# The even mixer's middle and finish in one block, with its kernel tables on four column groups and copied through device memory

**Trace summary.** How to read it: one execution, slowest core, us unless ns; L and a number is a source line. 1 busy time by engine, 2 the same in 40 slices (tenths; PEclk the granted TensorE clock), 3 DMA queues, 4 the chain that set the end, 5 groups by cost and what they waited for, 6 DMA issues and landing times. The chain is left out here.

```text
span 2049.4 us, 26562 instructions
## 1 busy us (share of the span) xinstructions
PE 1968.8 (96%) x8558; PEld 991.7 (48%) x8558; DVE 755.3 (37%) x1954; ACT 399.2 (19%) x890; POOL 392.9 (19%) x384
## 2 busy tenths in 40 slices
PE   8998999999999999998999999999999999999997
PEld 4563554444444444444447666454444444444443
DVE  4852352222222222237441775352222222222237
ACT  3103021111111111111001676021111111111110
POOL 0001101111111111100110898300111111111100
PEclk9978999999999999998999999999999999999999
DMA  7235956999999999977520000965999999999976
GB/s 241 46 65 172 422 205 241 400 408 410 404 402 390 400 406 389 406 312 308 142 82 1 2 2 2 396 266 196 390 402 409 412 410 397 397 407 408 388 320 284
DMA packets 118513, 601.53 MB, mean 294 GB/s; under 512 B 39244, under 2 KB 42828, under 8 KB 80176
## 3 DMA queue, kind: packets, MB, share of 16 engines
q1 hardware_dynamic: 90800, 534.68, 66.1%
q0 software_dynamic: 27648, 65.99, 8.2%
HBM read 539.76 MB, written 91.23 MB: 308 GB/s over the span
## 5 line engine op out<-in xcount | busy, mean ns | idle before, releaser
L479 PE MATMUL moe_bank<-moe_weights,moe_xgT 128*128 128x512 f32 x1024 | 458.8, 601 | 18.7 <-DMA moe_weights<-in_ex_weights 18.4
L479 PEld LDWEIGHTS moe_bank<-moe_weights,moe_xgT 128*128 128x128 f32 x1024 | 190.5, 191 | 236.8 <-issue 217.1
L838 DVE TENSOR_TENSOR moe_hid<-moe_sil,moe_bank 128x256 f32<-128x256 f32 x98 | 41.3, 422 | 664.1 <-ACT moe_sil L701 664.1
L349 POOL DMA_INDIRECT y<-moe_xy,moe_rows x94 | 95.0, 1011 | 921.6 <-DVE moe_idx L818 558.4
L512 PE MATMUL moe_bank<-moe_weights,moe_hidT 128*128 128x512 f32 x512 | 230.5, 593 | 0.0
L482 PE MATMUL moe_bank<-wide,moe_xgT 128*64 128x512 f32 x512 | 226.6, 595 | 0.0
L482 PE MATMUL moe_bank<-moe_weights,moe_xgT 128*64 128x512 f32 x512 | 226.6, 595 | 0.0
L701 ACT ACTIVATE moe_sil<-moe_bank 128x256 f32<-128x256 f32 x98 | 37.7, 384 | 662.6 <-PE moe_bank L479 461.2
L846 DVE TENSOR_SCALAR moe_xy<-moe_bank,moe_sgate 128x512 f32<-128x512 f32 x98 | 73.6, 751 | 208.1 <-PE moe_bank L512 138.5
L334 POOL DMA_INDIRECT moe_xy<-h,moe_idx x98 | 100.2, 1023 | 254.5 <-issue 196.5
L512 PEld LDWEIGHTS moe_bank<-moe_weights,moe_hidT 128*128 128x128 f32 x512 | 92.5, 191 | 93.4 <-issue 93.4
(11 more groups left out here) (393 smaller groups left out, 2506.6 us busy)
## 6 DMA issues: line engine op xcount, KB each, us to landing
moe_weights<-in_ex_weights SPq DMA_DIRECT2D x96, 2048.0 KB, 19.8
moe_weights<-in_ex_weights SPq DMA_DIRECT2D x96, 1024.0 KB, 18.3
wide<-in_ex_weights SPq DMA_DIRECT2D x34, 2048.0 KB, 23.7
wide<-in_ex_weights SPq DMA_DIRECT2D x34, 1024.0 KB, 15.3
y<-moe_xy SPq DMA_DIRECT2D x8, 4096.0 KB, 26.4
moe_weights<-y SPq DMA_DIRECT2D x16, 1024.0 KB, 19.1
wide<-y SPq DMA_DIRECT2D x8, 1024.0 KB, 14.3
odd_win<-in_od_w_in_heads SPq DMA_DIRECT2D x1, 4288.0 KB, 20.9
```

The lines of the kernel that those rows point to most:

```text
L349: pool.indirect_dma_start(out=y_dram[:, :], out_offset=IndirectOffsetOnAxis(ap=rows[k][:, 0:1], axis=0), in_=y[k], in_offset=None, bounds_ ...
L479: mm = pe.matmul(bG[:, :], xgT[:, n, :], wgu[j][:, :, n, :], start=(n == 0), stop=(n == KC - 1))
```

**Starting point.**

| what | us |
|---|---|
| time, median of 3 runs (lowest to highest) | 2056.84 (2055.05 to 2058.27) |
| the profiled execution's own time | 2051.19 |
| its span in the profile | 2049.4 |
| TensorE busy | 1968.8 (96%) |
| VectorE busy | 755.3 (37%) |
| ScalarE busy | 399.2 (19%) |
| GpSimd busy | 392.9 (19%) |

**Reference program.**

```python
y = (jnp.einsum('blgp,ghp->blgh', x_re, c_re) - jnp.einsum('blgp,ghp->blgh', x_im, c_im) + d_skip * u)
y = jax.nn.gelu(y.reshape(bsz, seq, D_S5))
y_a = y * jax.nn.sigmoid(y @ w_glu + b_glu)

h = val * jax.nn.sigmoid(gate)
h = lax.conv_general_dilated(h, cv_w[:, None, :], (1,), [(CONV_WIDTH - 1, 0)], ...,
                             feature_group_count=D_CONV) + cv_b
y_b = jax.nn.silu(layer_norm(h, ln_g, ln_b))

mix = jnp.concatenate([y_a, y_b], axis=-1) @ w_out
h = layer_norm(ALPHA * h + mix, ln1_g[layer], ln1_b[layer])
h = layer_norm(ALPHA * h + moe(h, ...), ln2_g[layer], ln2_b[layer])     # 64 experts, 8 per token
```

**Change tried.** The second and the third block become one. The three convolution tiles run first, one after the other; then come the products of the first half of the groups, the mean of the norm, the products of the second half, the variance, and the gated product, which is accumulated in two parts (from the first two and the last two tiles of `gl`). The eviction of the second half's result moves from ScalarE to VectorE. The tables' product writes four groups of 32 partitions side by side instead of one, and its eviction has 128 x 128 elements instead of 32 x 512. The tables, and the convolution's gated inputs, go to device memory and are read back from there: 8 transfers instead of 16 for `toep`, and one store with 4 loads instead of 16 transfers for each convolution tile. The weights of the output product are loaded in two halves, the first when the convolution is done. The gated unit's weights are asked for right behind the tables.

```diff
-    def load_wide(sp, source):
+    def load_wide(sp, source, rows=slice(None)):
         loads.append(source)
-        sp.dma_start(g.wide[:], source).then_inc(g.wide_landed, 16)
+        sp.dma_start(g.wide[:, rows, :], source[:, rows, :]).then_inc(g.wide_landed, 16)
...
-        e.kern = outer.sb("kern", [2 * GS, NJ, LC * GS])
+        e.kern = outer.sb("kern", [P, NJ // QJ, LC * GS])
...
+        e.shift_memory = first_shifts[:].rearrange("p t c x -> p (t c x)")
+        e.stage_stored = [outer.sem(f"stage_stored{t}") for t in range(PAIRED)]
+        e.kern_stored = outer.sem("kern_stored")
         even_in_project(nc, g, w, e)
-        s5_and_conv(nc, g, e, yT)
-        even_finish(nc, g, w, e, yT)
+        even_middle(nc, g, w, e, yT)
...
+            def store_kernels(r):
+                sp.wait_ge(kern_ready, r + 1)
+                sp.dma_start(g.kern_dram[r], e.kern[:, r, :]).then_inc(e.kern_stored, 16)
+
             for t in range(PAIRED - 1):
                 sp.wait_ge(stage_ready, t + 1)
-                store_shifts(sp, e, t, sig[:, (t + 1) % 2, :])
+                sp.dma_start(g.stage_dram[t], sig[:, (t + 1) % 2, :]).then_inc(e.stage_stored[t], 16)
+                load_shifts(sp, g, e, t)
+                store_kernels(t)
+            store_kernels(2)
+            sp.wait_ge(e.staged, 1)
+            sp.dma_start(g.stage_dram[2], e.last_h).then_inc(e.stage_stored[2], 16)
+            store_kernels(3)
             for t in range(PAIRED - 1):
-                sp.wait_ge(e.shifted[t], 16 * 16)
+                sp.wait_ge(e.shifted[t], 16 * 4)
...
-                for n in range(QJ):
-                    j = QJ * r + n
-                    for k in range(2):
-                        mm = pe.matmul(bank[r % 2][0:2 * GS, n * P:(n + 1) * P], e.bdiag[:, j, k, :],
+                for k in range(2):
+                    for n in range(QJ):
+                        j = QJ * r + n
+                        mm = pe.matmul(bank[r % 2][2 * GS * n:2 * GS * (n + 1), 0:P], e.bdiag[:, j, k, :],
                                        e.outof[k][:, j, 0:LC, :].rearrange("p l h -> p (l h)"), start=(k == 0), stop=(k == 1))
...
-                act.activation(e.kern[:, QJ * r:QJ * r + QJ].rearrange("h j c -> h (j c)"), bank[r % 2][0:2 * GS, :], ACT.Copy).then_inc(kern_ready, 1)
+                act.activation(e.kern[:, r, :], bank[r % 2][:, 0:P], ACT.Copy).then_inc(kern_ready, 1)
...
-def store_shifts(sp, e, t, staged):
-
-    for c in range(4):
-        for a in range(4):
-            at = TAPS - 1 - a
-            width = min(SEQ, HQ - at)
-            sp.dma_start(e.shifts[t][QP * a:QP * a + QP, c, at:at + width], staged[QP * c:QP * c + QP, 0:width]).then_inc(e.shifted[t], 16)
-
-
-def s5_and_conv(nc, g, e, yT):
-
-
-    with Part(nc, "s5") as s:
+def load_shifts(sp, g, e, t):
+
+    sp.wait_ge(e.stage_stored[t], 16)
+    for a in range(4):
+        at = TAPS - 1 - a
+        width = min(SEQ, HQ - at)
+        sp.dma_start(e.shifts[t][QP * a:QP * a + QP, :, at:at + width],
+                     g.stage_dram[t, :, 0:width].rearrange("(c j) x -> j c x", j=QP)).then_inc(e.shifted[t], 16)
...
+def even_middle(nc, g, w, e, yT):
+
+    with Part(nc, "mid") as s:
         HALF = NJ // 2
         toep = s.sb("toep", [P, G, P])
         state = s.sb("state", [P, 2, NJ, NCH + 1])
         prod = s.sb("prod", [P, 4, HALF, NCH])
         decays = s.sb("decays", [P, NJ, NCH])
+        wglu, eps = s.sb("wglu", [P, CT, DS5]), s.sb("eps", [P, 1])
         ysb = e.into[:].rearrange("p j c s -> p (j c s)")[:, 0:G * NCH].rearrange("p (g k) -> p g k", k=NCH)
         wide_flat = g.wide[:].rearrange("p k d -> p (k d)")
         diag = wide_flat[:, KC * DS5:KC * DS5 + PAIRED * 4 * NQ * QP].rearrange("p (t v n c) -> p t v n c", t=PAIRED, v=4, n=NQ)
+        of_tiles = lambda flat: flat.rearrange("p (k t) -> p k t", t=SEQ)
+        gl, sq = of_tiles(e.shift_memory[:, 0:CT * SEQ]), of_tiles(e.shift_memory[:, CT * SEQ:2 * CT * SEQ])
+        cen = of_tiles(prod[:].rearrange("p a j k -> p (a j k)"))
+        sg = of_tiles(state[:].rearrange("p c j k -> p (c j k)")[:, 0:CT * SEQ])
+        root = of_tiles(decays[:].rearrange("p j k -> p (j k)"))
+        std, rstd = root[:, 0, :], root[:, 1, :]
...
+        conv_bank = [bY[2], bY[3], bV[0][0]]
+        b_mean, b_var, glu_bank = bV[0][1], bV[1][0], [bY[0], bY[1], bV[1][1], bV[0][0]]
...
+            load_shifts(sp, g, e, PAIRED - 1)
             sp.wait_ge(cleared, 1)
+            sp.wait_ge(e.kern_stored, 16 * 4)
             for m in range(LC):
                 at = GS * (LC - 1 - m)
-                for q in range(2):
-                    sp.dma_start(toep[GS * m:GS * m + GS].rearrange("p (j q) c -> p q j c", q=2)[:, q, :, at:P],
-                                 e.kern[GS * q:GS * q + GS, :, 0:P - at]).then_inc(toep_ready, 16)
-            sp.wait_ge(e.staged, 1)
-            store_shifts(sp, e, PAIRED - 1, e.last_h)
+                sp.dma_start(toep[GS * m:GS * m + GS, :, at:P],
+                             g.kern_dram[:, :, 0:P - at].rearrange("r (g h) c -> h (r g) c", h=GS)).then_inc(toep_ready, 16)
+            sp.dma_start(wglu[:], w["s5_w_glu"][0].rearrange("(c p) f -> p c f", p=P)).then_inc(wglu_landed, 16)
+            sp.wait_ge(conv_done, PAIRED)
+            sp.wait_ge(plain_ready, 1)
+            out_rows = w["ev_w_out"][0].rearrange("(c p) n -> p c n", p=P)
+            g.load_wide(sp, out_rows, slice(0, KC // 2))
             for h in range(2):
-                sp.wait_ge(y_copied, 2 * h + 2)
+                sp.wait_ge(y_copied[h], 2)
                 for l in range(LC):
                     sp.dma_start(g.y_s5_dram[h * 2 * P:(h + 1) * 2 * P, l, :].rearrange("(g h) k -> h g k", h=GS),
                                  ysb[GS * l:GS * l + GS, G // 2 * h:G // 2 * (h + 1), :]).then_inc(y_stored[h], 16)
                 sp.wait_ge(y_stored[h], 16 * LC)
                 for t in range(2 * h, 2 * h + 2):
-                    sp.dma_start(yT[:, t, :], g.y_s5_dram[t * P:(t + 1) * P].rearrange("c l k -> c (l k)")).then_inc(y_moved, 16)
-            sp.wait_ge(y_moved, 64)
+                    sp.dma_start(yT[:, t, :], g.y_s5_dram[t * P:(t + 1) * P].rearrange("c l k -> c (l k)")).then_inc(y_moved[h], 16)
+            g.load_wide(sp, out_rows, slice(KC // 2, KC))
+            for h in range(2):
+                sp.wait_ge(y_moved[h], 32)
...
-                pe.wait_ge(toep_ready, 16 * 2 * LC)
+                pe.wait_ge(toep_ready, 16 * LC)
...
-            conv(0)
-            conv(1)
-            for h in range(2):
-                within(h)
-                across(h)
-            conv(2)
+            def mean():
+                pe.wait_ge(conv_copied, PAIRED)
+                pe.wait_ge(plain_ready, 1)
+                for k in range(CT):
+                    mm = pe.matmul(b_mean[:, :], g.c["ones"], yT[:, CT + k, :], start=(k == 0), stop=(k == CT - 1))
+                mm.then_inc(mean_done, 1)
+
+            def variance():
+                pe.wait_ge(rotated, 2)
+                pe.wait_ge(sq_ready, CT)
+                for k in range(CT):
+                    mm = pe.matmul(b_var[:, :], g.c["ones"], sq[:, k, :], start=(k == 0), stop=(k == CT - 1))
+                mm.then_inc(var_done, 1)
+
+            def gated(h):
+                if h == 0:
+                    pe.wait_ge(wglu_landed, 16)
+                    pe.wait_ge(y_copied[0], 2)
+                pe.wait_ge(gl_ready, 2 * h + 2)
+                for f in range(CT):
+                    for k in range(2 * h, 2 * h + 2):
+                        mm = pe.matmul(glu_bank[f][:, :], wglu[:, k, f * P:(f + 1) * P], gl[:, k, :], start=(k == 0), stop=(k == CT - 1))
+                    if h:
+                        mm.then_inc(glu_done, 1)
+
+            for t in range(PAIRED):
+                conv(t)
+            within(0)
+            across(0)
+            mean()
+            within(1)
+            across(1)
+            variance()
+            gated(0)
+            gated(1)
...
-            def take_conv(t):
+            for t in range(PAIRED):
                 act.wait_ge(conv_done, t + 1)
                 act.activation(yT[:, CT + t, :], conv_bank[t][:, :], ACT.Identity, bias=col["cv_b"][:, t:t + 1]).then_inc(conv_copied, 1)
-
-            take_conv(0)
-            take_conv(1)
-            for b in range(4):
-                h, q = b // 2, b % 2
-                act.wait_ge(y_done, h + 1)
-                act.activation(ysb[:, G // 2 * h:G // 2 * (h + 1), :].rearrange("p (j q) k -> p q j k", q=2)[:, q],
-                               bY[b][:, :].rearrange("p (j k) -> p j k", k=NCH), ACT.Copy).then_inc(y_copied, 1)
-            take_conv(2)
+            act.wait_ge(y_done, 1)
+            for q in range(2):
+                act.activation(ysb[:, 0:G // 2, :].rearrange("p (j q) k -> p q j k", q=2)[:, q],
+                               bY[q][:, :].rearrange("p (j k) -> p j k", k=NCH), ACT.Copy).then_inc(y_copied[0], 1)
```

(110 more changed lines are left out.)

**After the run.** The edit saved 1.1% of the run time.

| kernel | median, us | lowest to highest | ratio to before, 95% interval |
|---|---|---|---|
| before | 2055.05 | 2051.46 to 2058.27 | |
| after | 2032.59 | 2031.32 to 2035.18 | 0.989, 0.9868 to 0.9912 |

The change makes the kernel 1.1% faster; each median is that of five executions. The profiled execution took 2031.47 us over a span of 2029.7 us, with a mean granted TensorE clock of 0.989 instead of 0.982.

The account below looks back on a forecast made before the run. From 108.5 to 195.5 us it took TensorE's chain and a trip of the recurrence's result through memory as the bound; 16 us from a shorter way plus 1 from an earlier end made 17 us, so 2040 us, range 2030 to 2050.

Parts of the forecast that it names:

- an earlier end of the group products: Last group product, in the mixer: would end near 154 us instead of 155.2, counted as 1 us of gain.
- the mean between the products: Norm's mean, 5.37 us, now between the group products: may lift the clock, so part of the full-clock gain was expected.
- The tables on four column groups: Start of state products: last group's 1.93 us shrinks about 1.5 with eviction, products start near 107; 2.05 us wait goes.
- The clock: Group products: half clock before; at full clock all four would take some 14 us, not 27; only part expected.
- A shorter way from the last group product to the output product: Second half's trip through memory becomes the chain: about 23 to 25 us instead of 40.3, saving 16.
- the risk that it named: Halved gated product, starting cold after its wait, runs at half clock; part of the slower case, chance of slower 0.04.
- What follows the mixer: Everything after the mixer ends: nothing else is changed, so the mixer's gain is taken one to one.
- Slower, 2062 us: Group products and mean stay at half clock (36 us), gated product too, trip lengthened by weight loads: about 2062 us; slower 0.04.

**Why the time came out 1.1% lower, and where the prediction was right and wrong.**

The forecast was 2040 us in a range of 2030 to 2050 us, 17 us of gain; measured were 2032.59 us, 22.5 us less than before. The direction and the range were right. The sum came close partly by luck. It had 1 us for an earlier end of the group products and 16 us for a shorter way from there to the output product. In the traces the first is 5.6 us (an end at 149.57 instead of 155.13 us) and the second 14.4 us (26.06 instead of 40.41 us), so one term was 4.6 us too small and the other 1.6 us too large. And the mean between the products, which the forecast thought might bring the first, is not what brought it.

**The main cause.** Before, TensorE waited 2.05 us for the tables in front of the first product within the groups. Over that product the granted clock fell from 1.00 to 0.50 (1.2 instead of 2.4 GHz), and it stayed there until the third convolution tile: the group products themselves didn't bring it back. They took 26.7 us (128.41 to 155.13 us) instead of 14.8. After, the tables are there in time, there is no idle time ahead of the group products, and the clock is 1.00 from 132 to 152 us. A pause of 2.10 us put into the kernel after brings the half clock back, and with it a delay of the output product by 6.4 us; a pause of 1.20 us costs 1.1 us and no clock. By the two timelines, of the 19.9 us by which the output product moved, half clock accounts for 12.0 us in the group products and 1.0 us in the third convolution tile (8.09 instead of 7.05 us), and the wait for 2.05 us.

**The tables on four column groups: forecast to save about 1.5 us at the start of the state products, and to end the wait.** The wait went, as forecast. The start was mis-sized: it moved by 3.4 us (105.11 instead of 108.53). And what the end of the wait does to the clock had no term in the sum. The tables' part alone, in the old blocks and with the old order, makes the output product start 16.1 us earlier (ratio of the times 0.9933). Two things add up. The four table products take 0.64 us each instead of 1.93 and the last one starts 4.2 us earlier (100.78 instead of 105.02), of which the block's start keeps 3.4 us: two stores to memory, issued at 103.11 and 103.47 us, now stand ahead of it. And in the kernel with the tables' part alone the products that need the tables start 4.7 us earlier (123.68 instead of 128.41), of which 3.4 come from that start and 1.4 from the transfers: from the first one's issue to the product it takes 15.0 us with 8 transfers through memory, 16.4 with 16. That leaves a wait of 0.69 us instead of 2.05, and the clock holds. In the kernel after the margin is wider, for the third convolution tile now stands ahead of the group products too and keeps TensorE busy until 131.28 us.

**The clock: forecast to decide, and perhaps to be lifted by the mean that now stands between the products.** That the clock decides was right. That the mean would be what lifts it was not: with the mean moved behind them the four products still run at 1.00, in one run. The mean does lift a clock that has fallen: in the merged block with the old tables the wait was 3.65 us, the first half ran at half clock (7.09 us a product), the mean took 4.88 us, and the second half ran at full clock again (3.68 us for its first product). The group products were forecast to end near 154 us; they ended at 149.57 us.

**A shorter way from the last group product to the output product: forecast 23 to 25 us instead of 40.3.** It was 26.06 us (149.57 to 175.63). The terms of the forecast add up to 23 us; of the 3.1 us more, 1.6 are the risk that it named, TensorE cold after its wait for the second half. It waited 4.03 us for gelu, and the first eight records of the second part of the gated product took 5.23 us, the next eight 3.60. Another 1.6 us lie in the trip through memory with its eviction, skip and gelu, 14.6 us instead of 13. The 14.4 us saved on this way aren't a gain of their own: the third convolution tile and the mean, which stood in that stretch, now stand ahead of it. What the merge adds to the tables' part is 3.8 us at the start of the output product (179.46 to 175.63). Alone, with the old tables, it makes 7.6 us (187.98, ratio 0.996). The two parts overlap, since either recovers some of the half clock.

**What follows the mixer: taken one to one.** That holds to about 3 us. The output product starts 19.9 us earlier, and its first 48 records take 20.84 us instead of 23.86, since it began at granted clock 0.50 before (195 to 200 us, after a wait of 6.16 us) and at 1.00 after (after 2.80 us). The forecast had nothing for this. The difference at the end of the span is 19.7 us, that of the medians 22.5 us; later stages vary by several us from execution to execution, so these traces don't show how much of the 3 us lasts.

**Slower, 2062 us, if the products and the mean stay at half clock.** With 4.10 us of pause the kernel took 2051.16 us, in one run. Even so the mean brought the clock back in the middle, so this case has not been seen.

What stays open: each experiment has one trace, so it isn't shown in which share of the executions a wait of about 2 us leads to half clock. The mean clocks of the untraced executions hint at it. Half clock over 26 us lowers the mean clock of an execution of 2050 us by 0.006 (an estimate: 26 times 0.5, divided by 2050). Of 19 executions of the kernel before, 16 had a mean clock of 0.978 to 0.982 and took 2052.25 to 2061.78 us, and three had 0.986 to 0.987 and took 2044.28 to 2046.69 us: these three may have kept the clock. With the tables' part alone, nine of ten executions took 2037.59 to 2041.17 us, and one took 2051.18 us at a mean clock of 0.981: there the clock may have fallen, for the margin is narrow. Ten with the pause of 2.10 us spread from 2037.67 to 2048.74 us, five of the kernel after from 2031.32 to 2035.18. Column groups and the way through memory were not tried one without the other.

**What to carry to other kernels.**

A wait of 2 us on TensorE can cost seven times its length when what follows are products that don't raise the clock again, as the 2.05 us did here: read the granted clock of the stretch behind each wait, and price the wait with it. Where the clock is 0.50 over a busy stretch, look first at the idle time just ahead of it, and make the transfer that ends it land earlier, as the tables' part alone did. Moving other work into the gap is a second way; here it was not tried without also moving the transfers. Credit a change that brings data earlier with the clock, not only with the wait, and don't add the gains of two changes that both remove the same half clock.

**What the runs showed of the hardware.**

The group products kept a clock that was high and didn't raise one that was low. With no wait, or a short one, they ran 14.9 us in a row at 1.00. Of the waits ahead of the group products, 0.69 and 1.20 us left the clock at 1.00, and 2.05, 2.10, 3.65 and 4.10 us were followed by 0.50. Group products at 0.50 stayed there for 25 us in the kernel before, with TensorE busy all the time, while the mean brought the clock back within its own 4.88 to 6.03 us. The state products can do so too: in the kernel after they ran at 0.50 from 105.9 to 109.2 us and at 1.00 from 109.3 us on. The Trainium skill, in "TensorE: Matmul & The Clock Gate", section "What's actually happening", says that the default state is throttled and that activity releases it; the mean agrees with that, the group products, busy for 25 us at 0.50, don't show it.

The length of a wait alone doesn't settle it. Ahead of the state products, a wait of 3.69 us in the kernel after was followed by a clock of 0.60 from 105 to 109 us and 5.50 us of products; a wait of 3.67 us in the run with the tables' part alone was followed by 1.00 and 3.95 us. Ahead of the output product, waits of 2.77, 2.80, 2.80 and 2.94 us left the clock at 1.00, and two of 2.82 us were followed by 0.50 to 0.53 over the next 3 us. The two stretches ahead of and over the state products, first after, then the tables' part alone:

```profile
105.00:109.00 4.00, 3.89 (x84) 3.92 (x86) 3.89 (x4) 0.00 (x0) 3.61 (x3) 0.60 0.70 170
```

```profile
105.00:109.00 4.00, 3.83 (x128) 3.84 (x128) 3.83 (x3) 0.00 (x0) 3.61 (x2) 1.00 0.63 163
```

The Trainium skill's section "HAM oscillation — how this bites in real kernels" of the same page tells of a kernel in which a wait for data in each turn sends the next products to half clock. The fall after 2.05 us of waiting for the tables is of this kind, after a shorter wait than the page gives for its kernel.

The 16 records of a table product took 0.64 us with its four column groups side by side and 1.93 us one after the other: a factor of 3.0.
